# Per-token embedding moved to the second quad of experts, router logits made directly from the turned rows, last squares reordered

## The edit

The transfers of `p` and `w_ple_proj` are issued by GpSimd after the first quad's result has been added, and the embedding is computed in the second quad. Its former place in the buffers takes early weights: SyncE and GpSimd now issue unit 2 of the first quad in a new order, and experts 0 and 1 of unit 11 (the first quad's last part, 1 MB of its 2 MB) also come early. The logits are formed straight from the turned rows, without the transposed detour and the copy; the filler matmuls take the place that the embedding had. Row tile 1's squares go half to VectorE. At the end the last slice's squares come ahead of the turned copy, row tile 1's on VectorE.

```diff
@@ SyncE
+            sp.wait_ge(attn_ps, HEADS // 2)
+            load_early(sp, 1, (0, 1), second_early_in)
+            load_half_early(sp, 0)
             for t in range(TILES):
                 sp.wait_ge(summed, 2 * t + 2)
                 load_early(sp, 2, (t,), third_early_in_sp)
-            sp.wait_ge(squared, squares(1, 1) + 2)
-            load_early(sp, 1, (0,), second_early_in)
-            sp.wait_ge(logitsT_ps, 1)
+            sp.wait_ge(logits_ps, TILES)
             load_early(sp, 1, (2,), second_early_in)
-            sp.wait_ge(ple_ps, 2 * TILES)
-            load_early(sp, 1, (1, 3), second_early_in)
+            load_half_early(sp, 1)
             load_step(0, 0, slot_in, ring_free, 0, in_ring[RING:], "first")
@@ GpSimd
             load_early(pool, 0, (2, 3), first_early_in)
-            pool.dma_start(w_ple_sb, w_ple).then_inc(w_ple_in, 16)
+            load_early(pool, 1, (3,), second_early_in_pool)
             load_early(pool, 2, (2, 3), third_early_in)
             pool.wait_ge(main_s["scattered"], 2)
             pool.dma_start(g_final_row, a["g_final"].rearrange("(o n) -> o n", o=1)).then_inc(gain_row_in, 16)
+            pool.dma_start(p_sb, p_dram).then_inc(p_in, 16)
+            pool.dma_start(w_ple_sb, w_ple).then_inc(w_ple_in, 16)
@@ VectorE
             base_of(1, 0)
             dve.wait_ge(later_gains_in, 32)
-            for t in range(TILES):
-                turned_out(1, t, 5 + 2 * t, hT, 1)
-            base_of(1, 1)
+            turned_out(1, 0, 5, hT, 1)
+            dve.wait_ge(summed, 2 * TILES)
+            done(dve.tensor_tensor_reduce(square_dump_vec, half_of(h_sb, 1, 1), half_of(h_sb, 1, 1), 1.0, 0.0, ALU.mult,
+                                          ALU.add, sum_sq[:, sum_column(1, 1, 1):sum_column(1, 1, 1) + 1]))
...
+            for half in (1, 0):
+                turned_out(1, 1, 6 + half, hT, half)
...
-            dve.wait_ge(logitsT_ps, 1)
-            dve.tensor_copy(logitsT, psum[0:LOGIT_ROWS, 6, 0:SEQ]).then_inc(logitsT_sb, 1)
-            dve.wait_ge(logits_ps, 1)
+            dve.wait_ge(router_ready, 3 + GROUPS)
             for t in range(TILES):
+                dve.wait_ge(logits_ps, t + 1)
...
+                if s == SLICES - 1:
+                    dve.wait_ge(x_sliced, s + 1)
+                    done(dve.tensor_tensor_reduce(last_dump, slice_of(x_sb, 1, s), slice_of(x_sb, 1, s), 1.0, 0.0, ALU.mult,
+                                                  ALU.add, row_max[:, s, 1:2]))
+                    dve.wait_ge(squared, 4 + TILES * SLICES)
+                    dve.tensor_reduce(sum_sq[:, 8:10], row_max[:, 0:SLICES, :].rearrange("p s t -> p t s"), AX, ALU.add
+                                      ).then_inc(based, 2)
                 dve.wait_ge(turned_ps, 8 + s + 1)
@@ TensorE, router stage
-            embed(0, 0, 0)
...
-            for c in range(4):
-                for part in range(2):
-                    last = pe.matmul(psum[SECOND_HALF * part:SECOND_HALF * part + GROUPS + EXPERTS, 6, 0:SEQ],
-                                     router[:, 4 * part + c, :], hT[:, 4 * part + c, :],
-                                     start=(c == 0), stop=(c == 3), skip_group_check=True)
...
+            def logits_of(t, c, start, stop):
+
+                return pe.matmul(psum[:, 5 - t, 0:LOGIT_COLS], hT[:, c, t * P:(t + 1) * P], router[:, c, :],
+                                 start=start, stop=stop)
...
+            for c in range(8):
+                last = logits_of(0, c, c == 0, c == 7)
             last.then_inc(logits_ps, 1)
-            embed(0, 1, 0)
-            embed(0, 1, 1)
-            embed(1, 0, 0)
-            embed(1, 0, 1)
-            embed(1, 1, 0)
+            for half in (1, 0):
+                pe.wait_ge(turned_vec, TILES + (2 if half else 3))
+                for c in range(4 * half, 4 * half + 4):
+                    last = logits_of(1, c, c == 4, c == 3)
+            last.then_inc(logits_ps, 1)
+            stay_warm(0, 28)
             pe.wait_ge(chosen, 1)
...
-            embed(1, 1, 1)
+            stay_warm(0, 4)
@@ TensorE, second quad, after its up projection
                         pe.wait_ge(gain_ready, 1)
+                        embed()
                     pe.wait_ge(s["hid_ready"], n + 1)
@@ ScalarE, last slices
+                if s == SLICES - 1:
+                    act.wait_ge(x_sliced, s + 1)
+                    square_slice(0)
                 act.wait_ge(turned_ps, 8 + s + 1)
                 act.activation(gateT[:, 2 * s, :], psum[:, 5, 0:SEQ], ACT.Copy, scale=gains[:, 2, 2 * s:2 * s + 1]
                                ).then_inc(turned_act, 1)
```

More of the change, by code:

```diff
@@ L58 @@
 EARLY = (4, 2, 6)
+HALF_EARLY, HALF = 11, 2
 FIRST_EXPERT_UNIT = W_IN_UNITS + W_OUT_UNITS - len(EARLY)
@@ L110, in layer_kernel @@
         pool_scale = sbuf("pool_scale_sb", POOL_GROUPS)
-        router = ctx.enter_context(nc.sbuf_tensor("router", [P, 8, GROUPS + EXPERTS], F32))
+        router = ctx.enter_context(nc.sbuf_tensor("router", [P, 8, LOGIT_COLS], F32))
         router_bias = sbuf("router_bias", LOGIT_COLS)
@@ L123, in layer_kernel @@
         row_inv = ctx.enter_context(nc.sbuf_tensor("row_inv", [P, TILES, HEADS], F32))
-        routing = sbuf("routing", 12 * TILES * EXPERTS)
+        routing = sbuf("routing", 720)
         tiny = ctx.enter_context(nc.sbuf_tensor("tiny", [P, 16, TILES], F32))
@@ L136, in layer_kernel @@
         edge = consts[:, C_EDGE:C_KEPT].rearrange("p (g t) -> p g t", g=POOL_GROUPS)
-        small = routing[:, :].rearrange("p (i t e) -> p i t e", i=12, t=TILES)
+        small = routing[:, 0:640].rearrange("p (i t e) -> p i t e", i=10, t=TILES)
         r1_sb = routing[:, 0:32]
@@ L156, in layer_kernel @@
         filler = hT[:, 0, 0:P]
+        half_early_place = [v_area[:, :], hT[:, 0:4, :].rearrange("p c t -> p (c t)")]
         bucket_of = v_area[0:BUCKETS, 0:SEQ]
@@ L172, in layer_kernel @@
         last_scatterT = [scatterT, pool_area[:, 1280:1536]]
-        w_ple_sb = bias_area[:, :].rearrange("p (c n) -> p c n", c=2)
+        w_ple_sb = pool_area[:, 768:2816].rearrange("p (c n) -> p c n", c=2)
         early_place = [
@@ L186, in layer_kernel @@
         g_final_row = attn_area[0:1, 1024:2048]
-        pT = attn_area[:, 1536:2048].rearrange("p (c t) -> p c t", c=2)
-        p_sb = h_sb[:, 0, 512:1024].rearrange("p (t n) -> p t n", t=TILES)
+        pT = x_sb[:, 0, 512:1024].rearrange("p (c t) -> p c t", c=2)
+        p_sb = x_sb[:, 0, 0:512].rearrange("p (t n) -> p t n", t=TILES)
+        square_dump = bias_area[:, 0:512]
+        last_dump = pool_area[:, 1792:1792 + SLICE]
+        square_dump_vec = bias_area[:, 512:1024]
         gateT = bias_area[:, :].rearrange("p (c t) -> p c t", c=8)
@@ L224, in layer_kernel @@
         probs_scaled, attn_ps, attnT_sb, mix_ps = map(sem, ("probs_scaled", "attn_ps", "attnT_sb", "mix_ps"))
-        logitsT_ps, logitsT_sb, logits_ps, exp_in, exp_out, chosen, rank_ps, routed = map(
-            sem, ("logitsT_ps", "logitsT_sb", "logits_ps", "exp_in", "exp_out", "chosen", "rank_ps", "routed"))
+        logits_ps, exp_in, exp_out, chosen, rank_ps, routed = map(
+            sem, ("logits_ps", "exp_in", "exp_out", "chosen", "rank_ps", "routed"))
         pT_ps, pT_sb, ple_ps, ple_sb = map(sem, ("pT_ps", "pT_sb", "ple_ps", "ple_sb"))
@@ L233, in layer_kernel @@
                  "scattered")
-        first_early_in, second_early_in, third_early_in, third_early_in_sp = map(
-            sem, ("first_early_in", "second_early_in", "third_early_in", "third_early_in_sp"))
+        first_early_in, second_early_in, second_early_in_pool, third_early_in, third_early_in_sp, half_early_in = map(
+            sem, ("first_early_in", "second_early_in", "second_early_in_pool", "third_early_in", "third_early_in_sp",
+                  "half_early_in"))
         w_in_u, w_in_qk, w_in_v = map(sem, ("w_in_first_u", "w_in_first_qk", "w_in_first_v"))
@@ L287, in load_early, with load_half_early @@
                     queue.dma_start(place, (w_gate, w_up)[kind][0, part][:, e, n * i:n * i + n]).then_inc(arrived, 16)
+        def load_half_early(queue, e):
+            queue.dma_start(half_early_place[e], w_down[0, HALF_EARLY % 4][:, e, :]).then_inc(half_early_in, 16)
         def broadcast(row):
@@ L298, in squares @@
         def squares(which, t):
-            return 4 * which + 2 * t - (2 if which else 0) + (TILES * SLICES - 4 if which == 3 else 0)
+            return 4 * which + 2 * t - (2 if which else 0) + (TILES * SLICES - 6 if which == 3 else 0)
         def sum_column(which, t, part):
@@ L362, in load_step @@
                     sp.wait_ge(free, step * STEP_UNITS + position - base + 1)
-                    if comes_by_part(stage, q, kind):
+                    if stage == "first" and u == HALF_EARLY:
+                        sp.dma_start(expert_unit(position % RING)[:, HALF:, :], w_down[quad0 + q, part][:, HALF:, :]
+                                     ).then_inc(arrived[position % RING], 16)
```

(122 more changed lines are left out.)

12 lines of the change are left out of this document (1 added, 11 removed).

## The program it belongs to

```python
x = x + concat(attention(q, k, v), pool_mixer(u)) @ W_out        # h = RMSNorm(x), z = h @ W_in
h = rms_norm(x, g_ffn)
logits1, logits2 = h @ w_r1 + b_r1, h @ w_r2[g] + b_r2[g]        # 4 groups; 8 experts in each
# best group by softmax, in it the best two experts; y = gated sum of SwiGLU experts
x = x + y
gate = sigmoid(rms_norm(x, g_ple) @ w_ple_gate)
x = x + (p @ w_ple_proj) * gate                                  # p: 256 x 256, w_ple_proj: 256 x 1024
out = rms_norm(x, g_final)
```

## Where the time went without the edit

| what | value |
|---|---|
| time, median of 3 | 585.72 us |
| the profiled execution's own time, its span | 585.7 us, 583.6 us |
| TensorE matmuls busy | 440.1 us (75%) |
| VectorE, ScalarE, GpSimd busy | 85.4, 74.4, 21.3 us |
| bytes moved by DMA, mean rate over the span | 223.75 MB, 383 GB/s |
| chain that ended last | DMA 48%, PE 45% |
| SyncE's queue waiting at L369 for TensorE (L1051) to give slots back | 137.4 us in 9 waits |

### Its profile

How to read it: one execution, slowest core, us unless ns; L and a number is a source line. 1 busy time by engine, 2 the same in 40 slices (tenths; PEclk the granted TensorE clock), 3 DMA queues, 4 the chain that set the end, 5 groups by cost and what they waited for, 6 DMA issues and landing times.

```text
span 583.6 us, 6436 instructions
## 1 busy us (share of the span) xinstructions
PE 440.1 (75%) x2711; PEld 217.7 (37%) x2711; DVE 85.4 (15%) x245; ACT 74.4 (13%) x197; POOL 21.3 (4%) x42
## 2 busy tenths in 40 slices
PE   9999999998946864487448754875475596778993
PEld 8886544542512331123112411231124141444551
DVE  2005341520100110011001000100013010011116
ACT  4001142620001000000000000000000000021116
POOL 0108001000000000000000000000000000000000
PEclk9999999999967886878787778777886887899998
DMA  8999959789999999999999999999999999999941
GB/s 318 407 311 354 414 218 357 286 298 411 431 424 428 428 428 429 427 427 426 431 427 429 427 428 428 430 430 428 427 427 427 426 428 428 376 360 361 361 163 72
DMA packets 43225, 223.75 MB, mean 383 GB/s; under 512 B 4432, under 2 KB 21504, under 8 KB 32576
## 3 DMA queue, kind: packets, MB, share of 16 engines
q1 hardware_dynamic: 41472, 217.80, 91.9%
q0 software_dynamic: 1568, 5.52, 2.6%
q10 hardware_dynamic: 160, 0.07, 0.0%
HBM read 222.32 MB, written 1.06 MB: 383 GB/s over the span
## 4 chain that ended last, share of the span: by engine, by line
DMA 48%; PE 45%; SPq 2%; issue 2%; DVE 1%; ACT 1%; DVEq 0%; ACTq 0%
DMA ring<-in_w_down 20%; DMA ring<-in_w_up 19%; PE psum L1312 11%; DMA ring<-in_w_gate 9%; PE psum L1072 7%; PE psum L1292 5%; PE psum L1127 5%; PE psum L1437 3%; PE psum L1076 2%; PE psum L1265 2%; PE psum L1051 1%; PE psum L1392 1%; SPq L369 1%; PE psum L1220 1%; PE psum L1489 1%
## 5 line engine op out<-in xcount | busy, mean ns | idle before, releaser
L1312 PE MATMUL psum<-ring,bias_area 128*32 128x512 f32 x896 | 127.9, 727 | 93.6 <-DMA ring<-in_w_down 41.3
L1312 PEld LDWEIGHTS psum<-ring,bias_area 128*32 128x32 f32 x896 | 33.3, 129 | 168.9 <-issue 168.0
L1072 PE MATMUL psum<-hT,ring 128*128 128x256 f32 x192 | 42.1, 380 | 0.0
L1265 PEld LDWEIGHTS psum<-pool_area,h_sb 128*128 128x128 f32 x256 | 34.8, 216 | 19.1 <-issue 17.7
L1265 PE MATMUL psum<-pool_area,h_sb 128*128 128x128 f32 x256 | 36.5, 303 | 6.8 <-issue 6.2
L1437 PE MATMUL psum<-ring,bias_area 128*32 128x512 f32 x256 | 33.0, 674 | 10.4 <-DMA ring<-in_w_up 6.3
L1072 PEld LDWEIGHTS psum<-hT,ring 128*128 128x128 f32 x192 | 36.3, 190 | 5.4 <-issue 0.4
L1489 PE MATMUL psum<-ring,bias_area 128*128 128x512 f32 (+1 forms) x80 | 30.6, 517 | 0.4 <-ACT bias_area L575 0.4
L1127 PE MATMUL psum<-ring,hT 128*128 128x512 f32 x64 | 29.5, 599 | 0.0
L1392 PE MATMUL psum<-qk_area,pool_area 128*128 128x512 f32 x48 | 22.0, 601 | 5.4 <-DVE qk_area L928 5.4
L1292 PE MATMUL psum<-ring,bias_area 128*32 128x512 f32 x208 | 24.1, 595 | 0.7 <-ACT bias_area L546 0.7
(11 more groups left out here) (199 smaller groups left out, 319.7 us busy)
## 6 DMA issues: line engine op xcount, KB each, us to landing
ring<-in_w_down SPq DMA_DIRECT2D x32, 2048.0 KB, 17.8
ring<-in_w_gate SPq DMA_DIRECT2D x31, 2048.0 KB, 18.9
ring<-in_w_up SPq DMA_DIRECT2D x30, 2048.0 KB, 19.4
ring<-in_w_in SPq DMA_DIRECT2D x3, 2048.0 KB, 18.2
ring<-in_w_out SPq DMA_DIRECT2D x2, 2048.0 KB, 10.0
ring<-in_w_ple_gate SPq DMA_DIRECT2D x4, 1024.0 KB, 14.4
x_sb<-in_x SPq DMA_DIRECT2D x2, 512.0 KB, 4.4
ring<-in_w_in SPq DMA_DIRECT2D x1, 1024.0 KB, 8.8
```

Of the source, the lines that this page charges most:

```text
L1072: return pe.matmul(psum[:, chunk_bank[m], half:half + SEQ], w[c // 2][:, c % 2, P * m:P * m + P], hT[:, c, :], start=(c == 0 and m % 2 == ...
L1265: last = pe.matmul(psum[:, bank, P * (c % 4):P * (c % 4) + P], eighths(h_sb, t, c), select[:, t, :, :], start=(t == 0), stop=(t == 1))
L1312: last = pe.matmul(psum[SLOTS * e:SLOTS * e + SLOTS, bank, :], lhsT[:, SLOTS * e:SLOTS * e + SLOTS], slots[e][:, lo:lo + 512], start=start ...
```

## Expected

From about 123 us the DMA engines were taken to bound the kernel. The terms 3.1 + 0.2 - 0.5, about 2.8 us slower, partly softened, gave 588.2 us, range 586.2 to 589.8 us.

## On the chip

New time over old: 1.0081, so slower.

The changed kernel takes 590.99 us (median of 4 executions, 588.70 to 591.52) where the kernel before takes 585.61 us (median of 4, 585.35 to 586.59): a ratio of 1.0081 with a 95% interval of 1.0052 to 1.0110. It is slower, and by more than forecast. The profiled execution is the quickest of the four, 588.70 us with a span of 586.9 us; the other three lie between 590.81 and 591.52 us, so the page alone understates the loss.

What follows compares the result with a forecast made beforehand.

Steps and rivals of the forecast that it cites:

- The bytes: After the first quad, w_ple_proj and p enter the dense DMA stream: 1.31 MB at 0.428 MB per us, 3.1 us more.
- The half unit fetched early: Half of unit 11 coming early leaves a gap before the next issue at 126.69 us; given nothing.
- The fillers: Before the rank matmuls, 28 fillers take about 6.0 us, until 115.9 us; the first quad starts 0 to 0.4 us later.
- The embedding hides in TensorE's waits: In the second quad, the embedding's work fits into TensorE's waits; no time was added for it.
- The tail: At the end, first sigmoid over 1 us sooner, but the next already waited for the gate's matmuls: 0.5 us off.
- The way to the other side: Fillers end before the choice, first quad over 2 us earlier, half of unit 11 saves 2.5 us: 583.8 us; faster 0.11.
- softening: In the sum, faster fillers or overlapping small transfers would partly soften the slowdown; no separate size stated.

## Afterwards

### Why the prediction was right in direction and wrong in size

The forecast was 588.2 us, range 586.2 to 589.8 us; the median came out at 590.99 us, beyond the range, with the quickest execution at 588.70 us inside it.

**The main cause of the outcome.** Two costs stand against a real gain. The embedding's 1.31 MB of weights and inputs were moved from stretches in which the DMA engines had room into the stretch in which they bound the kernel: adding just those transfers, at that point, to the kernel before took it from 586.18 to 589.40 us, 3.2 us. And 28 filler matmuls in front of the rank matmuls hold the first quad back: with 12 the changed kernel took 587.16 us in place of 590.99 us, 3.8 us. With 12 fillers and without the transfers it took 583.56 us, 2.6 us less than the kernel before.

**The bytes: right.** The step was 1.31 MB at 0.428 MB per us, 3.1 us; measured 3.2 us in the kernel before with the same bytes added.

**The half unit fetched early: right.** It was given no worth; with all of unit 11 through the ring the kernel took 590.88 us against 590.99 us.

**The fillers: right mechanism, mis-sized term, and this is the step that failed.** The prediction said that 28 fillers take about 6.0 us and make the first quad start 0 to 0.4 us later. That took the pace from four instructions at the kernel's start, at the full clock. Their starts from 7.3 to 7.6 us are three steps of about 0.1 us, so the 56 instructions come to 5.6 us by that reading and not to 6.0. In the changed kernel's profile they took 6.50 us, the rank matmuls started 0.45 us later than before, and that execution took 588.70 us, near the forecast. But in three other profiled kernels with 28 fillers (without the transfers, without the embedding's work, with all of unit 11 through the ring) TensorE's granted clock was 0.50 from about 110 us on, that is 1.2 GHz of 2.4 GHz; the fillers took 8.1 us and the rank matmuls started at 117.8 us, 2.15 us later than the 115.66 us of before. The term was 1.7 us too small in such executions. The Trainium skill, "TensorE: Matmul & The Clock Gate", Part 1, says that the gate knows only half and full rate; the granted clock of 0.50 and 1.00 in these windows agrees. That the other three executions of the changed kernel, at 590.81 to 591.52 us, were slow for this reason is an inference: only one of the four has a trace. It fits the kernel with the embedding's work left out, whose times fall into two pairs near 589.0 and 590.6 us; the trace of 590.70 us has the slow fillers.

What TensorE did before the fall can be read: 32 instructions of 128x40 with the turned rows as weights in 3.66 us, then the fillers, which multiply the identity by itself. Before the change the same place held embedding matmuls of 128x512 and logit matmuls of 256 columns, and the granted clock was 1.00 through the stage in its profile and in that of the kernel before with the transfers added. That the short matmuls bring the fall about was not tried alone, nor were fillers on other data; the cause stays open.

**The embedding hides in TensorE's waits: nearly.** It runs from 187 to 199 us, and the down projection after it starts at 200.24 us where the kernel before starts it at 190.34 us. In the profiled execution the ring's slots came back in time: the up projections of the second and third quads start 58.72 us apart. With all of unit 11 through the ring and with 12 fillers, both profiled with the clock fallen, they were 59.62 and 59.63 us apart, and 58.72 us with the embedding's work left out. So 0 to 0.9 us was missing in the sum. The medians, 589.78 us without that work and 590.99 us with it, also hold a different share of executions with slow fillers and do not measure it.

**The tail: right mechanism, smaller.** 0.5 us were taken off; 0.3 us showed. The first sigmoid came 0.9 us sooner relative to the last slice, not over 1 us, then the gate's matmuls on TensorE set the rest, the second sigmoid waiting 1.03 us for them.

**The way to the other side** named fillers that end before the choice, a first quad over 2 us earlier and 583.8 us. With 12 fillers they no longer hold the rank matmuls back much (113.94 to 114.30 us, 1.4 to 1.7 us before those of the kernel before), yet 587.16 us is still slower than the 586.12 us of the kernel before beside it. This rival counted the half unit as worth 2.5 us. With 12 fillers the gap is still there, 150 and 207 GB/s in the two windows from 124 to 128 us. That the kernel without the transfers and with 12 fillers came out at 583.56 us, close to 583.8, has nothing to do with this rival, which kept the transfers.

**The sum.** The terms gave 2.8 us, which on 585.72 us is 588.5 us; the forecast of 588.2 us took 0.3 us off for softening that did not show. As measured, from the 583.56 us of the kernel with 12 fillers and without the transfers: 3.2 us for the bytes and 2.2 us for the 16 further fillers at the full clock make 589.0 us, against 588.70 us in the quick execution. With the clock halved the rank matmuls come another 1.7 us later, and the embedding can cost up to 0.9 us: 590.7 to 591.6 us, against 590.81 to 591.52 us in the other three.

### What to carry to other kernels

Where the DMA engines bind, count a transfer that enters the dense stretch at its full price, as the 3.2 us for 1.31 MB here; move bytes into an idle stretch, not out of it. Fetching something early only helps if the next issue is not held back by a slot that comes free at a fixed time. Work that only fills a wait must end before what is waited for, also when it runs at half the clock: count fillers by their slow pace, not by the quick one. When a kernel's few executions differ by more than those of the kernel before, as here with 2.8 us against 1.2 us, the single profile may show the rare case.

### What the runs showed of the hardware that was not expected

TensorE's granted clock fell to 0.50 while the engine was occupied without a gap: the windows show it busy for the full 2.00 us of each 2 us, with matmuls of 40 and then 128 columns one behind the other, from 109.8 us to about 113 us. It did so in four profiles of kernels that share this stage (three with 28 fillers, one with 12) and not in two others that share it too. The last pause before it, 0.3 us near 105 us, is in all six. Being busy by the profile did not keep the clock up.

A transfer of 1 MB from GpSimd's queue took 20.7 us to land in the dense stream (20.0 us in the kernel before with it added) and 8.7 us where the kernel before issues it, at 87 us. The kernel's time grew by far less than those 20 us: by 3.2 us for this and the 256 KB of `p` together.
